# Four plain weight units in place of seven products for one gate pair, rotation on GpSimd, and a new order of the mix

### Which function is being tuned?

```python
def swiglu(h, w1, w3, w2):
    return (jax.nn.silu(h @ w1) * (h @ w3)) @ w2

def reference(x, mem, ...):
    for l in range(DEPTH):                      # 2 layers, x is 256 x 1024
        h = rmsnorm(x, norm_ffn1[l])
        x = x + 0.5 * swiglu(h, ffn1_w1[l], ffn1_w3[l], ffn1_w2[l])

        h = rmsnorm(x, norm_mix[l])
        proj = h @ w_in[l]
        rq, rk, rv, rg, sq, sk, sv, mq, gl = jnp.split(proj, SPLIT_POINTS, axis=-1)
        ret = retention(rotary(rq), rotary(rk), rv)          # 4 heads, two chunks of 128
        ret = rmsnorm(ret, ret_gn[l]) * jax.nn.silu(rg)
        swa = sliding_window_attention(sq, sk, sv, swa_sinks[l])
        mk, mv = jnp.split(rmsnorm(mem, norm_mem[l]) @ w_mem_kv[l], 2, axis=-1)
        mo = memory_attention(mq, mk, mv)
        gates = jax.nn.sigmoid(gl.reshape(B, S, 3, D))
        merged = (gates[:, :, 0] * (ret @ w_up_ret[l])
                  + gates[:, :, 1] * (swa @ w_up_swa[l])
                  + gates[:, :, 2] * (mo @ w_up_mem[l]))
        x = x + merged @ w_o[l]

        h = rmsnorm(x, norm_ffn2[l])
        x = x + 0.5 * swiglu(h, ffn2_w1[l], ffn2_w3[l], ffn2_w2[l])
    return rmsnorm(x, norm_final)
```

### Which lines change?

The pair `gm` (the gates of the memory branch) is no longer made of seven products but of four plain units `gm0.0`, `gm0.1`, `gm1.0`, `gm1.1`; it drops out of `ADDED`. The rotation of retention's q and k moves from VectorE (steps `rotq` and `rotk`) to GpSimd (one step `rot`), which runs it between its DMA issues, in the same instruction stream. Product 6 of `rk` gets its weight sum from an accumulating DMA, and product 6 of `rg` from VectorE, where it was the other way round. The order of the mix stage is a new one. Two waits of VectorE in the evacuation of products go.

```diff
--- before.py
+++ after.py
@@ -74,7 +74,7 @@
 MIX_PAIRS = {"sq": ("sq0", "sq1"), "rk": ("rq0", "rk0"), "rv": ("rv0", "rv1"), "rg": ("rg0", "rg1"),
              "gs": ("gs0", "gs1"), "mq": ("mq0", "mq1"), "gr": ("gr0", "gr1"), "gm": ("gm0", "gm1")}
 SCHEDULE = """
-mk0.1+xt0 mk1.0+xt1 mk1.1 skv.0 sq1.0 mkt S_sum S_hi S_lo sq0.0 skt sq0.1 sq1.1 mv0.0 sqt rk:5 s0 mv0.1 mv1.0 e0 s1 mv1.1 rk:1 rk:3 e1 pt0 rk:6 mv_out rv0.0 pv0 pt1 rk:7 rk:2 s2 rk:4 rg:5 pv1 rotq rv0.1 rg:1 e2 s3 rv1.0 rg:3 rotk pt2 rg:6 rqt rv1.1 e3 rg:2 rkt pv2 rg:7 mq1.0 rg:4 gs:5 pt3 gs:1 gs:3 rs gs:6 pv3 gs:2 st mq1.1 gs:7 ro re gs:4 us0.0 us0.1 mq0.0 mq0.1 gr:1 us1.0 gr:5 mqt gr:3 us1.1 mkT_in gr:6 rt gr:2 gr:7 ur0.0 ur0.1 gr:4 mv_in gm:5 ms me gm:1 ur1.0 mn gm:3 ur1.1 mpt gm:6 mpv gm:7 gm:2 um0.0 gm:4 um0.1 x_in um1.0 mg0 um1.1 wo0.0 mg1 wo1.0 wo0.1 wo1.1+yt0
+mk0.1+xt0 mk1.0+xt1 mk1.1 skv.0 sq0.0 S_sum sq1.0 S_hi S_lo mkt sq1.1 sq0.1 skt mv0.0 sqt rk:5 mv0.1 s0 mv1.0 s1 e0 rk:1 rk:3 pt0 rk:6 mv1.1 mv_out rk:2 pv0 rk:7 e1 rv0.0 s2 rk:4 rg:5 rot pt1 rg:1 rqt pv1 rv0.1 e2 s3 rv1.0 e3 rg:3 pt2 rg:6 rv1.1 rkt rg:7 pv2 rg:2 rg:4 pt3 gs:5 rs gs:1 pv3 gs:3 gs:6 st gs:2 gs:7 us0.0 gs:4 ro us0.1 us1.0 mq1.0 us1.1 re mq1.1 mq0.0 mq0.1 gr:5 mqt gr:3 gr:1 rt mkT_in gr:6 gm0.0 gr:7 gr:2 gr:4 mv_in ms me ur0.0 mn x_in ur0.1 gm0.1 ur1.0 mpt gm1.0 ur1.1 mpv um0.0 um0.1 gm1.1 um1.0 mg0 um1.1 wo0.0 mg1 wo1.0 wo0.1 wo1.1+yt0
 """.split()
 
 PAIR_OF, STEPS = {}, []
@@ -117,7 +117,7 @@
 SUMS = {5: "11", 6: "22", 7: "12", 4: "21"}
 SUM_EARLY = {7: 1}
 LAST_USE = {"11": (5, 1), "12": (4,), "21": (2,), "22": (7,)}
-ADDED = {(0, 'gm'): (7,), (0, 'gr'): (7,), (0, 'gs'): (7, 4), (0, 'rg'): (6, 7, 4), (0, 'rk'): (7, 4), (1, 0): (7, 4), (1, 1): (6, 7, 4), (1, 2): (7, 4), (1, 3): (6, 7, 4), (2, 0): (6, 7, 4), (2, 1): (6, 7), (2, 2): (6, 7, 4), (2, 3): (6, 7, 4)}
+ADDED = {(0, 'gr'): (7,), (0, 'gs'): (7, 4), (0, 'rg'): (7, 4), (0, 'rk'): (6, 7, 4), (1, 0): (7, 4), (1, 1): (6, 7, 4), (1, 2): (7, 4), (1, 3): (6, 7, 4), (2, 0): (6, 7, 4), (2, 1): (6, 7), (2, 2): (6, 7, 4), (2, 3): (6, 7, 4)}
 
 
 def needs(l, pair, m):
@@ -267,7 +267,7 @@
 G_FFN1, G_MIX, G_MEM, G_RET, G_FFN2 = (KT * i for i in range(5))
 G_SINK = 5 * KT
 NG = G_SINK + SWA_H
-DVE_STEPS = 28
+DVE_STEPS = 24
 X_PARTS = [slice(0, BLK // 2), slice(BLK // 2, BLK), slice(BLK, D)]
 SUBS = UW // BLK
 EARLY = 2
@@ -674,7 +674,7 @@
                 for o in split_after[l * NI + i]:
                     add_quarters(o)
 
-            PER = 5
+            PER = 5 + 4 * 3
             for l in range(DEPTH):
                 def at(n):
                     return l * PER + (3 + n)
@@ -683,6 +683,27 @@
                     for s in ffn_steps(l, f):
                         if s[0] != "gt" and s != ("down", f, DOWNS[l, f][-2]):
                             quarters_after(l, AT[l][s])
+
+                n = 3
+
+                def rotate(qk, t):
+                    nonlocal n
+                    pool.wait_ge(*done_of(l, ("rq0", "rk0")[qk], t))
+                    src = stB[:, t, qk * BLK:(qk + 1) * BLK].rearrange("p (h d) -> p h d", h=RET_H)
+                    av = rot_a[:, :].rearrange("p (h d) -> p h d", h=RET_H)
+                    bv = rot_b[:, :].rearrange("p (h d) -> p h d", h=RET_H)
+                    half = RET_DK // 2
+                    cos = rot[:, 0, t].unsqueeze(1).broadcast_to([P, RET_H, P])
+                    if n > 3:
+                        pool.wait_ge(rotated, l * 4 + (qk * TT + t))
+                    pool.tensor_tensor(av, src, cos, ALU.mult).then_inc(pool_step, 1)
+                    for lo, hi in ((0, half), (half, 0)):
+                        sin = rot[:, 1, t, lo:lo + half].unsqueeze(1).broadcast_to([P, RET_H, half])
+                        pool.tensor_tensor(bv[:, :, lo:lo + half], src[:, :, hi:hi + half], sin, ALU.mult)\
+                            .then_inc(pool_step, 1)
+                    n += 3
+                    pool.wait_ge(pool_step, at(n))
+                    pool.tensor_tensor(src, av, bv, ALU.add).then_inc(rotated, 1)
 
                 pool.wait_ge(msq_ready, l * 3 * TT + TT)
                 inv_rms(rstd, msq, TT, rstd_ready, at(1))
@@ -700,11 +721,17 @@
                 for s in STEPS:
                     if s[0] != "step":
                         quarters_after(l, AT[l][s if s[0] == "prod" else ("mix", s[1])])
+                    elif s[1] == "rot":
+                        pool.wait_ge(mv_stored, 16 * (l + 1))
+                        for qk in range(2):
+                            for t in range(TT):
+                                rotate(qk, t)
                     elif s[1] == "ro":
                         pool.wait_ge(retsq_ready, l * 2 * RET_H + 2 * RET_H)
-                        inv_rms(rstd_r, msq_r, 2 * RET_H, retstd_ready, at(4))
+                        inv_rms(rstd_r, msq_r, 2 * RET_H, retstd_ready, at(n + 1))
                 pool.wait_ge(msq_ready, l * 3 * TT + 3 * TT)
-                inv_rms(rstd, msq, TT, rstd_ready, at(PER))
+                inv_rms(rstd, msq, TT, rstd_ready, at(n + 2))
+                assert n + 2 == PER
                 ffn(2)
 
             for t in range(TT):
@@ -1734,10 +1761,6 @@
                     dst = buf[:, t, j * BLK:(j + 1) * BLK]
                     taken = snap_late[other][:, :] if k in ("gr", "gm") else dst
                     dve.wait_ge(minus_ready, l + 1)
-                    if k == "gr":
-                        dve.wait_ge(*out_of(l, f"us{j}t{t}"))
-                    if k == "gm":
-                        dve.wait_ge(gates_used, l * 8 + (TT * j + t + 1))
                     dve.wait_ge(*full(l, name))
                     dve.wait_ge(*out_of(l, f"p0_{k}_{other}"))
                     if n == 2:
@@ -1746,29 +1769,8 @@
                         i = nc.vector.scalar_tensor_tensor(dst, bank(name)[:, :], minus_rstd[:, t:t + 1], taken, op0=ALU.mult, op1=ALU.subtract)
                     i.then_inc(free(name), 1)
 
-                def rotate(qk, t):
-
-                    dve.wait_ge(*done_of(l, ("rq0", "rk0")[qk], t))
-                    src = stB[:, t, qk * BLK:(qk + 1) * BLK].rearrange("p (h d) -> p h d", h=RET_H)
-                    av = rot_a[:, :].rearrange("p (h d) -> p h d", h=RET_H)
-                    bv = rot_b[:, :].rearrange("p (h d) -> p h d", h=RET_H)
-                    half = RET_DK // 2
-                    if qk or t:
-                        dve.wait_ge(rotated, l * 4 + (qk * TT + t))
-                    nc.vector.tensor_tensor(av, src, rot[:, 0, t].unsqueeze(1).broadcast_to([P, RET_H, P]), ALU.mult)
-                    for lo, hi in ((0, half), (half, 0)):
-                        sin = rot[:, 1, t, lo:lo + half].unsqueeze(1).broadcast_to([P, RET_H, half])
-                        i = nc.vector.tensor_tensor(bv[:, :, lo:lo + half], src[:, :, hi:hi + half], sin, ALU.mult)
-                    own(i)
-                    settled()
-                    nc.vector.tensor_tensor(src, av, bv, ALU.add).then_inc(rotated, 1)
-
                 def step(s):
-                    if s in ("rotq", "rotk"):
-                        dve.wait_ge(mv_stored, 16 * (l + 1))
-                        for t in range(TT):
-                            rotate(int(s == "rotk"), t)
-                    elif s == "S_sum":
+                    if s == "S_sum":
                         left_sums(l, 0, hM)
                     elif s == "S_lo":
                         left_parts(l, 0)
```

### What does the profiler show before the change?

The page is one execution under the profiler, slowest core; times in us unless marked ns, Lnnn a source line. Parts: engine busy times, 40 slices in busy tenths (PEclk is TensorE's granted clock), DMA queues, the critical chain, the costliest instruction groups (busy, mean ns, idle before and its releaser), DMA issues.

```text
span 1459.9 us, 17973 instructions
## 1 busy us (share of the span) xinstructions
PE 1436.2 (98%) x6814; PEld 1191.7 (82%) x6814; DVE 1164.9 (80%) x1322; ACT 979.9 (67%) x1434; POOL 68.5 (5%) x95
## 2 busy tenths in 40 slices
PE   8999999999999999999999999999999999999997
PEld 6888888878888888888887888887888888888886
DVE  7998756788769968798789986577987788688984
ACT  6777666858756747676677775768686666576673
POOL 0000000000000000000000000000000000010000
PEclk9999999999999999999999999999999999999999
DMA  9999646666856577889939887557866565878891
GB/s 369 266 279 270 253 152 256 195 213 207 247 151 247 178 266 265 254 264 299 323 117 288 274 238 272 198 198 205 225 194 242 178 215 193 330 200 273 274 267 44
DMA packets 49670, 342.47 MB, mean 235 GB/s; under 512 B 5585, under 2 KB 6225, under 8 KB 8881
## 3 DMA queue, kind: packets, MB, share of 16 engines
q1 hardware_dynamic: 37392, 259.54, 46.9%
q0 software_dynamic: 8912, 63.84, 22.4%
q10 hardware_dynamic: 3280, 17.95, 3.2%
HBM read 333.96 MB, written 7.34 MB: 234 GB/s over the span
## 4 chain that ended last, share of the span: by engine, by line
PE 89%; DMA 5%; DVE 4%; issue 1%; SPq 1%; ACT 1%; POOLq 0%; POOL 0%; DVEq 0%; ACTq 0%
PE bank L734 27%; PE bank L736 27%; PE bank L735 27%; PE bank L791 4%; DMA raw<-in_stream 2%; DMA raw_q<-in_stream 2%; DVE w_lo L1536 2%; PE bank L942 1%; PE bank L1069 1%; PE bank L1051 1%; PE bank L968 1%; DVE raw L1533 1%; PE bank L954 1%; DVE bT_lo L1560 0%; PE bank L966 0%
## 5 line engine op out<-in xcount | busy, mean ns | idle before, releaser
L1536 DVE TENSOR_TENSOR w_lo<-raw,w_hi 128x1024 fp32r<-128x1024 f32 x356 | 419.0, 1220 | 134.4 <-ACT w_hi L1142 133.6
L1142 ACT ACTIVATE w_hi<-raw 128x1024 fp32r<-128x1024 f32 x356 | 356.6, 1052 | 158.7 <-PE bank L736 117.8
L734 PE MATMUL bank<-w_hi,hT_lo 128*128 128x512 f32 (+1 forms) x676 | 265.9, 393 | 1.0 <-DVE w_lo L1536 0.7
L736 PE MATMUL bank<-w_lo,hT_hi 128*128 128x512 f32 (+1 forms) x676 | 260.8, 386 | 0.0
L735 PE MATMUL bank<-w_hi,hT_hi 128*128 128x512 f32 (+1 forms) x676 | 260.5, 385 | 0.0
L734 PEld LDWEIGHTS bank<-w_hi,hT_lo 128*128 128x128 f32 x676 | 127.6, 189 | 28.7 <-issue 4.5
L734 PE MATMUL bank<-w_hi,S_lo 128*128 128x512 f32 x372 | 147.9, 398 | 0.8 <-ACT snap L1223 0.8
L736 PEld LDWEIGHTS bank<-w_lo,hT_hi 128*128 128x128 f32 x676 | 127.4, 189 | 25.9
L735 PEld LDWEIGHTS bank<-w_hi,hT_hi 128*128 128x128 f32 x676 | 127.7, 189 | 23.9
L736 PE MATMUL bank<-w_lo,S_hi 128*128 128x512 f32 x372 | 145.2, 390 | 0.0
L735 PE MATMUL bank<-w_hi,S_hi 128*128 128x512 f32 x372 | 144.8, 389 | 0.0
(11 more groups left out here) (227 smaller groups left out, 2485.8 us busy)
## 6 DMA issues: line engine op xcount, KB each, us to landing
raw<-in_stream SPq DMA_DIRECT2D x154, 1024.0 KB, 6.4
raw_b<-in_stream SPq DMA_DIRECT2D x33, 1024.0 KB, 7.5
raw_q<-in_stream SPq DMA_DIRECT2D x33, 1024.0 KB, 9.2
raw<-in_stream POOLq DMA_DIRECT2D x32, 1024.0 KB, 8.6
raw_x<-in_stream SPq DMA_DIRECT2D x24, 1024.0 KB, 5.0
raw_b<-in_stream POOLq DMA_DIRECT2D x15, 1024.0 KB, 9.9
raw_q<-in_stream POOLq DMA_DIRECT2D x11, 1024.0 KB, 11.9
raw<-in_stream SPq DMA_DIRECT2D x8, 256.0 KB, 6.7
```

Source lines behind the costliest of these rows:

```text
L734: nc.tensor.matmul(dst, xl, wh[:, a:b], start=first, stop=False, skip_group_check=more)
L736: return nc.tensor.matmul(dst, xh, wl[:, a:b], start=False, stop=last, skip_group_check=more)
L1142: nc.scalar.activation(slots(o)[0][:, part], raw_slot(s)[:, part], ACT.Copy).then_inc(hi_split, 1)
L1536: nc.vector.tensor_tensor(lo[:, part], raw_slot(s)[:, part], hi[:, part].bitcast(F32), ALU.subtract)\
```

### How long did it take before?

| quantity | value |
|---|---|
| time, median of 3 runs | 1460.31 us (1459.73 to 1461.7) |
| the profiled execution, its own time | 1461.7 us |
| its span in the trace | 1459.9 us |
| TensorE matmul busy | 1436.2 us (98%), 6814 matmuls |
| VectorE busy | 1164.9 us (80%) |
| ScalarE busy | 979.9 us (67%) |
| GpSimd busy | 68.5 us (5%), 95 instructions |
| HBM traffic | 234 GB/s over the span |

### Faster or slower?

Slower: a run takes 1.0% more time than it did.

The kernel after takes 1474.87 us (1473.6 to 1475.37) beside 1460.02 us (1457.61 to 1461.7) of the kernel before: a ratio of 1.0103, 95% interval 1.0087 to 1.0118. It is slower by about 15 us, where 1464.3 was forecast, and it lies above the range.

The account below looks back on a forecast made before the run. The prediction took TensorE to bound the stretch that the change touches. It summed 1460.3 + 5.5 for added matmuls - 3.5 for smaller gaps + 2 for GpSimd waits and clock loss = 1464.3 us, range 1456 to 1473.

Parts of the forecast that it names:

- the price of GpSimd: Mix stage: GpSimd rotates in order with its accumulating loads, rqt soon behind; 2 us allowed for new waits and clock loss.
- the gaps in the early part of the mix: Early mix: TensorE idle plus low clock, estimated at 6 and 4 us per layer, shrinks by about a third, 3 to 4 us.
- the matmuls are paid in full: Gate pair gm: twelve more matmuls per layer at 0.2275 us add 5.5 us in both layers.
- My strongest case for the other side: Early mix: the reordered stage closes both gaps, 10 us, and GpSimd's rotations hide, giving about 1456 us; faster had chance 0.2.

### Why was the prediction wrong?

**The main cause.** GpSimd's rotation and VectorE's instructions with two SBUF inputs take turns. In the new order this holds up VectorE just ahead of an attention evacuation that the fourth block of score matmuls waits for. With the rotation left out of the changed kernel it took 1456.8 us (ratio to the original 0.9965); with it, 1474.9 (1.0103). So the rotation on GpSimd costs 0.0138 x 1460 = 20 us in this order, give or take some 3. The traces of the two runs differ by 18.5 us: 13.5 us more TensorE idle time and 5.0 us more matmul time. The idle time stands in two gaps of 6.3 and 6.7 us and one of 0.7; behind the first the matmuls start 0.43 us apart instead of 0.23 for some 3 us, and the granted clock is 0.80 and 0.86 over windows of 17 and 24 us around the two. With memsets in place of the rotation, which keep GpSimd busy nearly as long (112.3 us beside 116.7) but read nothing, the kernel took 1458.4 us (0.998): about 18 of the 20 us come with the reading, and about 2 with a busy GpSimd. Late DMAs of GpSimd don't explain the gaps: in the changed kernel VectorE waits for no DMA in the 33 us ahead of the late evacuation, in either layer.

**The step that failed: the price of GpSimd.** I allowed 2 us of new waits for moving the rotation to GpSimd, and it cost some 20, because I looked only at GpSimd's own queue: its DMAs in order behind the rotation, and the transposes of q behind it. Neither was the cost: the changed kernel's list of TensorE waits has none for a DMA of GpSimd and none for the rotated q. I had also counted the rotation as gone from VectorE. It was not: rotating on VectorE cost it 16.2 us of busy time (1133.9 us with it, 1117.7 without, in the new order), and rotating on GpSimd cost it 17.1 us (1134.8). The time of a sum went from 2.29 to 3.37 us, that of four weight splits from 4.6 to 7.9. The Trainium skill, "SBUF — State Buffer", section "SBUF: two separate sides", says that VectorE and GpSimd share a port pair as an exclusive lock, which a VectorE instruction with two SBUF inputs contends for against a GpSimd instruction that reads SBUF. The traces agree: two-input sums and splits were stretched, instructions that read PSUM and one SBUF tensor weren't (1.94 us for four beside a rotation, 1.95 without it), and memsets, which only write, left four splits at 4.62 us.

**The step that was mis-sized: the gaps in the early part of the mix.** I expected the new order to shrink the old gaps by a third, 3.5 us, since the sum that blocked VectorE still stood ahead of the evacuation. It did stand there, but VectorE waited 2.08 us for its load instead of 5.74, and the evacuation began at 298.03 us instead of 301.64. So the gaps are nearly closed: TensorE idles 0.7 us there in layer 0 and 0.0 in layer 1 instead of 3.5 and 2.2, at full clock. Which part of the new order brought the load forward wasn't tried. The changed kernel without rotation is about 5 us faster than the original although it pays for the additional matmuls. With their 5.5 us, the rest of the change gains some 10 us, what I had named as the most that could be won. This figure holds for a kernel without any rotation; no run shows the new order with a rotation that costs nothing.

**What held: the matmuls are paid in full.** Four plain units for the one gate pair were priced at 24 matmuls of 0.2275 us, 5.5 us (the starts in the trace stand 0.2267 us apart). Done alone in the original order, they cost 7.4 us (1467.8 beside 1460.3, ratio 1.0048, 1.0033 to 1.0063): 5.6 us more TensorE busy time and two new waits of 0.8 us. The 30 us of VectorE work that fell away bought nothing that the time shows.

**Where the sum went wrong.** With the sizes that the runs give it reads: 1460 + 5.5 for the matmuls, about -10 for the closed gaps, which gives the 1456 of the kernel without rotation, and some +20 for the rotation on GpSimd: about 1475. The -10 and the +20 are differences of these same runs, so that this sum closes proves nothing; it shows where the forecast of 1464.3 was off, which had -3.5 and +2 in the last two places. My strongest case for the other side, both gaps closed and the rotation hidden at about 1456 us, came out within 1 us when the rotation was left out. What I took as given there, that GpSimd's work can hide beside VectorE's, is what failed.

**It isn't the move alone.** Moving only the rotation to GpSimd in the original order left the time where it was (1460.8 beside 1460.3, ratio 1.0003, 0.9993 to 1.0012) with VectorE's busy time unchanged (1163.5 and 1164.9 us). There the splits are stretched too (four took 6.26 us), but the fourth score block starts 1.6 us after the evacuation has ended and waits for nothing. Nor is the new order better off with VectorE: with the rotation put back there it took 1484.4 us (1.0156), since TensorE then waited 15.7 us for the rotation itself. In the places that were tried, the new order hides the rotation on neither engine. Whether another place in it would, on either, is open.

### What carries over to other kernels?

Before moving elementwise work from VectorE to GpSimd, look at what VectorE runs beside it: here those were instructions with two SBUF inputs, and VectorE got back as waiting about what it gave away (17.1 us for 16.2), with no idle time to be seen, only longer instructions. Compare the duration of one and the same instruction in both traces, not the busy shares. And a closed gap is worth only what the new order doesn't open elsewhere: ask of each wait of the bounding engine what its producer has to finish first, and at what speed.

### What did the runs show of the hardware that was not expected?

VectorE and GpSimd took turns instruction by instruction, as the ends of their instructions show. VectorE's instructions of the changed kernel, one by one, and then GpSimd's:
```profile
316.39 3.37 DVE L1560 TENSOR_TENSOR raw_x<-raw_x,raw 128x2048 f32<-128x2048 f32 x1
319.69 1.74 DVE L1563 TENSOR_TENSOR w_lo<-raw,w_hi 128x1024 fp32r<-128x1024 f32 x1
321.36 1.74 DVE L1563 TENSOR_TENSOR w_lo<-raw,w_hi 128x1024 fp32r<-128x1024 f32 x1
323.02 1.22 DVE L1816 TENSOR_TENSOR ssum<-ssum,sexp 128x8 f32<-128x8 f32 x1
```
```profile
315.53 2.09 POOL L699 TENSOR_TENSOR rot_a<-stB,rot 128x512 f32<-128x512 f32 x1
317.58 2.77 POOL L702 TENSOR_TENSOR rot_b<-stB,rot 128x256 f32<-128x256 f32 x1
320.32 1.70 POOL L702 TENSOR_TENSOR rot_b<-stB,rot 128x256 f32<-128x256 f32 x1
322.10 2.12 POOL L706 TENSOR_TENSOR stB<-rot_a,rot_b 128x512 f32<-128x512 f32 x1
```
GpSimd's first product ends at 317.62, and the sum ends 2.14 us later, about its own 2.29; GpSimd's next product ends 0.59 us after the sum, and so on to the addition of eight columns, which ends 0.02 us after GpSimd's last instruction. So what a VectorE instruction loses is not set by its own length but by what is left of the GpSimd instruction that it meets: here about 1.1 us behind one of 512 columns (a sum of 2.29 us, and an addition of 0.16) and about 0.5 us behind one of 256 (a split of 1.22 us took 1.74). GpSimd loses too: its instructions of 512 columns grew from 1.30 to 2.1 us, those of 256 from 0.74 to between 1.70 and 2.77. An instruction with a single SBUF input can be held up as well: with the rotation alone moved to GpSimd, a `TENSOR_SCALAR` of eight columns took 0.66 us instead of 0.17 and ended at 315.69, just behind a GpSimd product that ended at 315.66.

Undisturbed, GpSimd's multiplication of 128x512 floats took 1.30 us beside 0.69 on VectorE. The Trainium skill, "GPSIMD Engine Reference", section "3.1 Elementwise — side-by-side cycle accounting", gives a factor of 1.96 for an addition of 2048 columns. The trace agrees: 1.9 for this product of 512 columns.
